# The experts of a mixture in native 4-byte matmuls on halves of 64 rows, without the split into high and low parts

## The chip, the cores and the metric

The kernel runs as one program on one core of a Trainium2 chip. The metric is the device time of one execution in microseconds. The kernel before takes 3171.93 us (median of 3 runs, 3168.93 to 3176.34).

## The reference

The reference is a transformer piece of two blocks on 512 tokens of width 1024. The first block (2 layers of attention and a convolutional feed-forward part) and the mixers of the second are not touched by the change. Both layers of the second block end in a mixture of experts: 32 experts stand in 4 groups of 8, and each token takes the best group and the best 2 experts in it, so that there are 1024 rows (token, expert) per layer. An expert is a gate matrix and an up matrix of 1024x512 and a down matrix of 512x1024, in 4-byte numbers, 6 x 1 MiB = 6.291 MB. Cut to what matters:

```python
def hier_moe(h, wr_g, br_g, wr_e, br_e, w_gate, w_up, w_down):
    ...
    e_val, e_sel = lax.top_k(fine, TOP_E)
    gate = (p_top * jax.nn.softmax(e_val, axis=-1)).reshape(-1)
    counts = jnp.bincount(expert_id, length=N_EXPERTS)
    ...
    def expert_block(args):
        xb, e = args
        return (jax.nn.silu(xb @ w_gate[e]) * (xb @ w_up[e])) @ w_down[e]
    ...
x = x + g2[:, None, :] * hier_moe(h, moe_wr_g[i], ...)
```

The rows per expert follow from the inputs by the reference. First layer of the mixture: 21, 24, 57, 58, 18, 4, 1, 21, 1, 0, 0, 0, 0, 1, 0, 2, 25, 21, 1, 22, 14, 14, 28, 13, 96, 64, 79, 163, 11, 205, 0, 60. Second: 2, 82, 6, 32, 15, 8, 24, 9, 88, 35, 12, 38, 24, 39, 1, 47, 54, 193, 21, 7, 48, 170, 35, 28, 1, 0, 0, 2, 1, 0, 2, 0.

## The kernel before, in words

Each layer's experts are one phase (`expert_phase`, L2662). A chain of small DVE operations (`RouterChain`, L2359) ranks the rows and lays them into blocks of 128 rows, each of one expert; an expert with more than 128 rows has two blocks, one with none has none (expert 0 always has one). It writes `slot_token` (which token stands in which row), `block_table` (the expert of each block) and `block_rows` (rows in a block). With the counts above the first layer has 28 blocks and the second 30.

For a block, SP issues six loads of 1 MiB into raw places (`ExpertWeights.load`, L2647): two slots each of gate, up and down. There are twelve places. Only the six loads of expert 0 stand ahead of the table; the second block's are issued when it is set (L2732). GpSimd gathers the block's rows of 4 KB (L2793), 32, 64 or 128 of them by the count (`move_rows`). PE turns them with transposes (L2828). Since the matmuls of the experts run in a 4-byte type of reduced precision, every operand is split in two: ACT casts a slot of weights to its high part (L2923), DVE subtracts to get the low part (L2967), the rows likewise (L2929, L2975), and a product is three matmuls, high by high, high by low and low by high (`split_product`, L150 to L152), with the turned rows stationary and 512 columns of weights moving. A block has 24 such products, 72 matmuls. SiLU, the product of gate and up, a transpose of the hidden rows and the down product follow, one block later in the order; half of the result is multiplied by a gain on DVE (L2994), the other half in a later phase (`Combine`, L3044); SP stores 32, 64 or 128 rows of 4 KB (L2763). `block_steps` unrolls four blocks, loops over pairs of blocks and ends with three steps more.

After each of the two phases, tokens gather their two result rows (`Combine`) and the next phase starts: attention after the first, the final norm (`combine_final_phase`, L4138) after the second.

Of the kernel before, what the change touches and what calls it, by code (L numbers as in the profile page):

```python
# [6 lines left out]
F32 = mybir.dt.float32  # L7
# [7 lines left out]
P = 128  # L15
# [112 lines left out]
class Chain:  # L128
# [5 lines left out]
    def link(self, ins):  # L134
        self.n += 1
        ins.then_inc(self.sem, 1)
        self.eng.wait_ge(self.sem, self.n)
# [1508 lines left out]
SLOT_ROWS = P  # L1646
MAX_BLOCKS = -(-SEQ // SLOT_ROWS)

SPARE = (SEQ * TOP_E - 1) // (SLOT_ROWS + 1)
BLOCKS = -(-(EXPERTS + SPARE) // 2) * 2  # L1650
LEAST_PAIRS = SEQ * TOP_E // SLOT_ROWS // 2
# [26 lines left out]
def constant_parts_2():  # L1678
    parts = {}
    parts["ones"] = np.ones((P, P), np.float32)  # L1680
    parts["before"] = (np.arange(P)[:, None] < np.arange(P)[None, :]).astype(np.float32)

    parts["bucket_start"] = np.tile(bucket_starts(), P // BUCKETS)[:, None].astype(np.float32)
    parts["tile_block"] = (np.arange(P)[:, None] // BUCKETS == np.arange(TT)[None, :]).astype(np.float32) * np.float32(HD_C ** 0.5)
    parts["index_e"] = np.broadcast_to(np.arange(EXPERTS, dtype=np.float32), (P, EXPERTS))
    parts["index_e_less"] = np.broadcast_to(np.arange(EXPERTS, dtype=np.float32) - EXPERTS, (P, EXPERTS))
    parts["index_block"] = np.broadcast_to(np.arange(BLOCKS, dtype=np.float32), (P, BLOCKS))
    parts["block_edge"] = np.broadcast_to(P * np.arange(BLOCKS + 1, dtype=np.float32), (P, BLOCKS + 1))
    parts["count_edge"] = np.broadcast_to(P * np.arange(MAX_BLOCKS, dtype=np.float32), (P, MAX_BLOCKS))
    parts["index_row"] = np.broadcast_to(np.arange(P, dtype=np.float32), (P, P))  # L1690
    parts["token_number"] = (1 + np.tile(np.arange(TT)[None, :] * P, (1, TOP_E)) + np.arange(P)[:, None]).astype(np.float32)
    return parts
# [666 lines left out]
class RouterChain:  # L2359


    def __init__(self, nc, ph, G, router, whole, late, early):

        self.nc, self.G, self.router = nc, G, router
        pairs = TOP_E * TT
        room = [late] + list(early)
        used = [0] * len(room)

        def kept(*shape):

            return place(0, *shape)

        def passing(*shape):

            n = int(np.prod(shape))
            return place(next(r for r in (1, 2, 0) if room[r].shape[1] - used[r] >= n), *shape)

        def place(r, *shape):
# [3 lines left out]
            used[r] += n  # L2382
            names = "abc"[:len(shape)]
            return flat.rearrange(f"p ({' '.join(names)}) -> p {' '.join(names)}", **{x: m for x, m in zip(names, shape)})

        self.ends_at = kept(BLOCKS, EXPERTS)
        self.ptop, self.diff, self.dexp, self.dsum, self.dinv = [kept(TT, 1) for _ in range(5)]
        self.block_end, self.valid, self.block_exp = [kept(n, 1)[:, :, 0] for n in (EXPERTS, BLOCKS, BLOCKS)]
        self.row = kept(pairs, 1)
        self.half, self.pairs = kept(1), kept(1)  # L2390
        self.pair_used = self.block_exp
        self.hot = whole[0]
        self.reached = passing(pairs, BLOCKS + 1)
        flat = whole[1].rearrange("p k n -> p (k n)")
        self.value = flat[:, 0:pairs * BLOCKS].rearrange("p (a b) -> p a b", b=BLOCKS)
        self.prod = passing(TOP_E, TT * EXPERTS)
        self.oh = passing(TOP_E, TT, EXPERTS)
        self.L = router.logits
        self.fine, self.eq, self.val, self.base = [passing(TT, EXPERTS) for _ in range(4)]
        self.both = flat[:, pairs * BLOCKS:pairs * BLOCKS + TT * EXPERTS].rearrange("p (t e) -> p t e", e=EXPERTS)  # L2400
        self.sums = flat[:, pairs * BLOCKS + TT * EXPERTS:pairs * BLOCKS + TT * EXPERTS + 2 * P]
        self.more = passing(EXPERTS, MAX_BLOCKS)
        self.gval, self.geq, self.gpen, self.other, self.gexp = [passing(TT, GROUPS) for _ in range(5)]
        self.gmax, self.gsum, self.gidx = [passing(TT, 1) for _ in range(3)]
        self.top = [passing(TT, 1) for _ in range(2)]
        self.idx = [passing(TT, 1) for _ in range(2)]
        self.n_blocks, self.block_start = passing(EXPERTS, 1)[:, :, 0], passing(EXPERTS, 1)[:, :, 0]
        self.blk, self.local = passing(pairs, 1), passing(pairs, 1)
        self.token = passing(BLOCKS, 1)[:, :, 0]
# [11 lines left out]
        self.marked = ph.sem("marked")  # L2421
        self.counted = ph.sem("counted")
        self.table_set = ph.sem("table_set")
        self.rows_set = ph.sem("rows_set")
        self.RANK, self.LIST, self.COUNT = [G["ps"][b] for b in (4, 5, 0)]

    def on_tensor(self, pe):
        nc, c2 = self.nc, self.G["c2"]
# [12 lines left out]
        for k in range(TOP_E):  # L2441
            pe.wait_ge(self.placed, k + 1)
            for n in range(TT):
                last = nc.tensor.matmul(self.LIST[:, 0:BLOCKS], rounded(self.hot[:, TT * k + n, :]), rounded(self.value[:, TT * k + n, :]),
                                        start=(k == 0 and n == 0), stop=(k == TOP_E - 1 and n == TT - 1))
        last.then_inc(self.listed, 1)
        pe.wait_ge(self.marked, 1)
        nc.tensor.matmul(self.COUNT[:, 0:BLOCKS], c2["ones"], self.valid[:, :], start=True, stop=True).then_inc(self.counted, 1)

    def on_scalar(self, act, first_weight):  # L2450
# [4 lines left out]
        first_weight()  # L2455
# [3 lines left out]
    def on_vector(self, dve, before_rank, before_list):  # L2459
# [3 lines left out]
        link = self.chain.link  # L2463
        E = EXPERTS
        all3 = lambda a: a[:, :, :]
        spread = lambda a, n: a.to_broadcast([P, TT, n])
        rows = lambda a, n: a.rearrange("p (o n) -> p o n", o=1).to_broadcast([P, TT, n])
        order = c2["index_e_less"]
        coarse = self.L[:, :, 0:GROUPS]
        link(V.tensor_reduce(all3(self.gmax), coarse, AX_X, ALU.max))  # L2470
# [9 lines left out]
        for k in range(TOP_E):  # L2480
# [6 lines left out]
            if k == 0:  # L2487
# [9 lines left out]
        count = self.RANK[:, TT * E:(TT + 1) * E].rearrange("p (e o) -> p e o", o=1)  # L2497
        link(V.tensor_tensor(all3(self.more), count.to_broadcast([P, E, MAX_BLOCKS]),
                             c2["count_edge"].rearrange("p (o m) -> p o m", o=1).to_broadcast([P, E, MAX_BLOCKS]), ALU.is_gt))
        link(V.tensor_reduce(self.n_blocks[:, :], all3(self.more), AX_X, ALU.add))  # L2500
        link(V.tensor_scalar(self.n_blocks[:, 0:1], self.n_blocks[:, 0:1], 1.0, None, ALU.max))
        link(V.tensor_tensor_scan(self.block_end[:, :], c2["ones"][:, 0:E], self.n_blocks[:, :], 0.0, ALU.mult, ALU.add))
        link(V.tensor_tensor(self.block_start[:, :], self.block_end[:, :], self.n_blocks[:, :], ALU.subtract))
        link(V.scalar_tensor_tensor(all3(self.base), rows(self.block_start[:, :], E), float(P),
                                    self.RANK[:, 0:TT * E].rearrange("p (t e) -> p t e", t=TT), ALU.mult, ALU.add))
        link(V.tensor_tensor(all3(self.prod), all3(self.base).rearrange("p t e -> p (t e)").rearrange("p (o n) -> p o n", o=1).to_broadcast([P, TOP_E, TT * E]),
                             self.oh[:, :, :, :].rearrange("p k t e -> p k (t e)"), ALU.mult))
        N = TOP_E * TT
        link(V.tensor_reduce(all3(self.row), all3(self.prod).rearrange("p k (t e) -> p (k t) e", t=TT), AX_X, ALU.add))
        link(V.tensor_tensor(all3(self.reached), all3(self.row).to_broadcast([P, N, BLOCKS + 1]),  # L2510
                             c2["block_edge"].rearrange("p (o b) -> p o b", o=1).to_broadcast([P, N, BLOCKS + 1]), ALU.is_ge))
        link(V.tensor_reduce(all3(self.blk), self.reached[:, :, 1:], AX_X, ALU.add))
        link(V.scalar_tensor_tensor(all3(self.local), all3(self.blk), -float(P), all3(self.row), ALU.mult, ALU.add))
        link(V.tensor_tensor(rounded(all3(self.value)), self.reached[:, :, 0:BLOCKS], self.reached[:, :, 1:], ALU.subtract))
        link(V.tensor_tensor(rounded(all3(self.value)), all3(self.value),
                             c2["token_number"].rearrange("p (n o) -> p n o", o=1).to_broadcast([P, N, BLOCKS]), ALU.mult))
        for k in range(TOP_E):
            at = slice(TT * k, TT * (k + 1))
            V.tensor_tensor(rounded(self.hot[:, at, :]), c2["index_row"].rearrange("p (o n) -> p o n", o=1).to_broadcast([P, TT, P]),
                            self.local[:, at, :].to_broadcast([P, TT, P]), ALU.is_equal).then_inc(self.placed, 1)  # L2520
        before_list()
        dve.wait_ge(self.listed, 1)
        listed = self.LIST[:, 0:BLOCKS]
        link(V.tensor_scalar(self.token[:, :], listed, 1.0, 0.0, ALU.subtract, ALU.max))
        V.tensor_copy(G["slot_token"][:, :], self.token[:, :]).then_inc(self.slots_ready, 1)
        V.tensor_scalar(self.valid[:, :], listed, 0.5, None, ALU.is_gt).then_inc(self.marked, 1)
        link(V.tensor_tensor(all3(self.ends_at), self.block_end[:, :].rearrange("p (o e) -> p o e", o=1).to_broadcast([P, BLOCKS, E]),
# [22 lines left out]

class Step:

# [1739 lines left out]
```

## Time and profile before

| what | value |
|---|---|
| median of 3 runs | 3171.93 us (3168.93 to 3176.34) |
| profiled execution, its span | 3178.1 us |
| busy in the span: PE, DVE, ACT, POOL | 2937.9, 2439.7, 1415.8, 414.1 us |
| moved by DMA | 667.28 MB, 210 GB/s over the span |
| first phase of experts, first load issued to next phase's first DMA | 1633.98 to 2168.97 us |
| second phase of experts, the same | 2577.87 to 3146.93 us |

The profiled execution has its own time only as its span: 3178.1 us, 6.2 us above the median of the runs. In the rows below, a group's row has the busy time, the mean ns of one instruction, and behind the second bar the idle time before it with what ended that; a row of the timeline has start, duration, engine, line and operands; a row of windows has the stretch, each engine's busy time with its count of instructions, the granted clock of TensorE, the share of the DMA engines and what they moved.

### The profile page before, as it was taken

What the parts mean: (1) busy time and instruction counts of PE and PEld (TensorE: products, weight loads), DVE (VectorE), ACT (ScalarE), POOL (GpSimd) and SP (SyncE); (2) the same over time, 40 slices, a digit from 0 to 9 for tenths busy, and PEclk for the clock granted to TensorE, in tenths of its full rate; (3) what the DMA queues carried; (4) which work ended last, traced back from release to release, by engine and by line L of the source; (5) the groups of instructions that cost most, each with busy time, mean ns of one, the idle gap of its engine ahead of it and who ended that gap; (6) DMA issues with size and microseconds to landing.
All of it is one profiled execution on the core that took longest, in us unless ns stands there. A gap on an engine that the chain in (4) does not pass through costs nothing. (4 is left out here: it accounts for less than half of the span.)

```text
span 3178.1 us, 40659 instructions
## 1 busy us (share of the span) xinstructions
PE 2937.9 (92%) x14090; PEld 2355.2 (74%) x14090; DVE 2439.7 (77%) x2679; ACT 1415.8 (45%) x1696; POOL 414.1 (13%) x245
## 2 busy tenths in 40 slices
PE   9988999999989999969979999995999979999995
PEld 7767888877777878736767888884765768888884
DVE  5575898565567996576978999996577679999996
ACT  1242221022323110172337777773426337777774
POOL 0010113301101113200000000001324000000001
PEclk9998999999989999989989999997999989999997
DMA  5142765332325663174249999984213259999994
GB/s 185 54 166 77 240 209 165 106 128 90 146 93 164 222 199 106 53 207 115 83 173 382 382 370 375 386 339 154 93 51 125 89 212 387 381 382 381 389 385 152
DMA packets 346651, 667.28 MB, mean 210 GB/s; under 512 B 22032, under 2 KB 138748, under 8 KB 338316
## 3 DMA queue, kind: packets, MB, share of 16 engines
q1 hardware_dynamic: 339756, 642.60, 57.0%
q0 software_dynamic: 6752, 22.81, 2.1%
q8 instruction: 85, 1.39, 0.2%
q14 instruction: 58, 0.48, 0.0%
HBM read 612.22 MB, written 53.13 MB: 209 GB/s over the span
## 5 line engine op out<-in xcount | busy, mean ns | idle before, releaser
L2967 DVE TENSOR_TENSOR expert_w_low<-expert_w_raw,expert_w_high 128x2048 fp32r<-128x2048 f32 x290 | 663.2, 2288 | 58.0 <-ACT expert_w_high L2923 56.5
L2923 ACT CAST expert_w_high<-expert_w_raw 128x2048 fp32r<-128x2048 f32 x290 | 554.9, 1915 | 196.9 <-PE bank L152 180.3
L150 PE MATMUL bank<-expert_w_high,expert_x_high 128*128 128x512 f32 x928 | 379.7, 409 | 6.5 <-DVE expert_w_low L2967 4.3
L150 PE MATMUL bank<-first_XH,first_w_high 128*128 128x512 f32 (+1 forms) x944 | 369.8, 392 | 0.0
L152 PE MATMUL bank<-expert_w_high,expert_x_low 128*128 128x512 f32 x928 | 365.3, 394 | 0.0
L151 PE MATMUL bank<-expert_w_low,expert_x_high 128*128 128x512 f32 x928 | 364.1, 392 | 0.0
L151 PE MATMUL bank<-first_XL,first_w_high 128*128 128x512 f32 (+1 forms) x944 | 363.4, 385 | 0.0
L152 PE MATMUL bank<-first_XH,first_w_low 128*128 128x512 f32 (+1 forms) x944 | 363.1, 385 | 0.0
L230 DVE TENSOR_TENSOR first_w_low<-first_w_raw,first_w_high 128x2048 fp32r<-128x2048 f32 (+2 forms) x94 | 287.1, 3054 | 3.2
L228 DVE CAST first_w_high<-first_w_raw 128x2048 fp32r<-128x2048 f32 (+2 forms) x94 | 111.6, 1187 | 161.6 <-PE bank L152 136.6
L1469 ACT ACTIVATE ffn_conv<-bank,ffn_taps 128x512 f32<-128x512 f32 x88 | 68.5, 780 | 361.8 <-PE bank L152 361.8
L2793 POOL DMA_INDIRECT expert_x_rows<-h_rows,slot_token x58 | 68.4, 1179 | 1123.8 <-PE bank L2828 855.5
L150 PEld LDWEIGHTS bank<-first_XH,first_w_high 128*128 128x128 f32 x944 | 179.7, 190 | 44.3 <-issue 9.6
L151 PEld LDWEIGHTS bank<-first_XL,first_w_high 128*128 128x128 f32 x944 | 179.5, 190 | 37.0 <-issue 2.9
L150 PEld LDWEIGHTS bank<-expert_w_high,expert_x_high 128*128 128x128 f32 x928 | 175.8, 189 | 39.9 <-DVE expert_w_low L2967 5.4
L152 PEld LDWEIGHTS bank<-first_XH,first_w_low 128*128 128x128 f32 x944 | 179.4, 190 | 34.8
L152 PEld LDWEIGHTS bank<-expert_w_high,expert_x_low 128*128 128x128 f32 x928 | 175.4, 189 | 38.6
L151 PEld LDWEIGHTS bank<-expert_w_low,expert_x_high 128*128 128x128 f32 x928 | 176.3, 190 | 31.9
L150 PE MATMUL bank<-expert_w_high,expert_hidden_high 128*128 128x512 f32 x464 | 182.1, 393 | 5.0 <-DVE expert_hidden_low L2980 5.0
L151 PE MATMUL bank<-expert_w_low,expert_hidden_high 128*128 128x512 f32 x464 | 181.8, 392 | 0.0
L152 PE MATMUL bank<-expert_w_high,expert_hidden_low 128*128 128x512 f32 x464 | 181.7, 392 | 0.0
L2967 DVE TENSOR_TENSOR expert_w_low<-modulation,expert_w_high 128x2048 fp32r<-128x2048 f32 x58 | 133.0, 2293 | 14.7 <-ACT expert_w_high L2923 14.0
(551 smaller groups left out, 5900.4 us busy)
## 6 DMA issues: line engine op xcount, KB each, us to landing
expert_w_raw<-in_moe_w_gate_dram SPq DMA_DIRECT2D x116, 1024.0 KB, 11.0
expert_w_raw<-in_moe_w_up_dram SPq DMA_DIRECT2D x116, 1024.0 KB, 13.6
expert_w_raw<-in_moe_w_down_dram SPq DMA_DIRECT2D x58, 1024.0 KB, 14.0
modulation<-in_moe_w_down_dram SPq DMA_DIRECT2D x58, 1024.0 KB, 14.4
ffn_mod_w<-in_ada_w_dram SPq DMA_DIRECT2D x48, 1024.0 KB, 4.9
first_w_raw<-in_w_up_dram SPq DMA_DIRECT2D x88, 512.0 KB, 6.4
first_w_raw<-in_w_down_dram SPq DMA_DIRECT2D x22, 1024.0 KB, 4.8
first_w_raw<-in_w_in_dram SPq DMA_DIRECT2D x20, 1024.0 KB, 5.0
```

The costliest lines, as they stand in the source:

```text
L150: nc.tensor.matmul(out, rounded(st[0]), rounded(mv[0]), start=start, stop=False)
L151: nc.tensor.matmul(out, rounded(st[0]), rounded(mv[1]), start=False, stop=False)
L152: return nc.tensor.matmul(out, rounded(st[1]), rounded(mv[0]), start=False, stop=stop)
L228: self.nc.vector.tensor_copy(rounded(high), raw).then_inc(self.high, 1)
L230: self.nc.vector.tensor_tensor(rounded(low), raw, high, ALU.subtract).then_inc(self.split, 1)
L1469: nc.scalar.activation(conv[:, i % 6, :], ps[i % BANKS][:, :], ACT.Identity, bias=taps[:, 3, ch:ch + 1], scale=taps[:, 2, ch:ch + 1]).then ...
L2793: pool.indirect_dma_start(xg[e % 2][0:rows, :], None, G["h_dram"][:, :], bass.IndirectOffsetOnAxis(ap=G["slot_token"][0:rows, e:e + 1], ax ...
L2923: nc.scalar.copy(rounded(high[:, part_of(e, n), :]), weights.place(place)).then_inc(w_high, 1)
L2967: nc.vector.tensor_tensor(rounded(low[:, part_of(e, n), :]), weights.place(place), high[:, part_of(e, n), :], ALU.subtract).then_inc(w_spl ...
```

## The change

The rows are laid out in halves of 64. A span is one expert with one half (narrow) or two (wide). There are three fixed narrow spans for experts 0, 1 and 2 (`FIRST`), then five times a wide and two narrow ones, then narrow ones; two spans wait at the end. Five wide spans are always run. By the counts above the first layer has 28 spans with 33 halves, the second 32 spans with 37 halves. All twelve loads of experts 0 and 1 stand ahead of the table, in own places. The weights are no longer split: a product is one 4-byte matmul with 64 turned rows stationary and 512 columns of the raw weights moving. Two such matmuls go to the two halves of the columns of the array, and so of the partitions of a bank: up below, gate above; of the down product the first 512 columns below, the others above. Gathers always move 64 rows, stores two times 64 rows of 2 KB. All results are multiplied by the gain when they leave PSUM, and `Combine` no longer does it. The table's chain on DVE has other and more steps, and waits for the rows' stores. The access patterns of the weights' loads are as before.

```diff
-SLOT_ROWS = P
...
+HALF = P // 2
+
+FIRST, WIDE = 3, 5
...
-            def up_slot(e, r):
...
-                    last = split_product(nc, gate_bank(e.parity, r // 2)[:, :], [x[:, e.parity, kk, :] for x in (xh, xl)], parts,
-                                         kk == 0, kk == KD - 1)
...
+            def up_part(s, part, ready, following):
+                for w in range(2):
+                    pe.wait_ge(loaded[weights.place(s.parity, 2 * part + w)], s.loads())
+                for h in s.halves:
...
+                    for k in range(KU):
+                        kk = KU * part + k
+                        for w in range(2):
...
+                            out = up_bank(h)[HALF * (1 - w):HALF * (2 - w), :]
+                            last = nc.tensor.matmul(out, xT[:, h.parity, kk, :], weights.view(s.parity, 2 * part + w)[:, k, :],
+                                                    start=(kk == 0), stop=(kk == KD - 1))
...
+            def step(n, j=None, last=False, end=False):
...
+                if to_up is not None:
+                    sp.wait_ge(first_used, this.at(-1))
+                    for r in range(2):
+                        weights.load(sp, r, this.parity, to_up)
+                    sp.wait_ge(up_done, before.halves[0].at())
+                    for r in range(2, UP):
+                        weights.load(sp, r, this.parity, to_up)
+                if to_down is not None:
+                    sp.wait_ge(down_done, Span(n - 2, j).halves[0].at())
+                    for r in range(UP, PLACES):
+                        weights.load(sp, r, before.parity, to_down)
+                    store(Span(n - 3, j))
...
-        nc.scalar.copy(rounded(high[:, part_of(e, n), :]), weights.place(place)).then_inc(w_high, 1)
...
+                        nc.vector.tensor_tensor(y[:, h.parity, :], down_bank(h)[:, :], gain[:, :], ALU.mult).then_inc(y_done, 1)
...
-        self.nc.vector.tensor_tensor(u[:, 0:BANK], u[:, 0:BANK], self.gate_row, ALU.mult).then_inc(self.gated, 1)
```

SP at the start of the first phase, before: six loads of expert 0 with the store of the last rows (`h_rows`) between, then the read of the table (L2732), then the second block's loads.

```order
L2647 DMA expert_w_raw<-in_moe_w_gate_dram 128x4x512 x2
L2647 DMA expert_w_raw<-in_moe_w_up_dram 128x4x512
L2727 DMA h_rows<-conv_mix_gate_c 128x1024
L2647 DMA expert_w_raw<-in_moe_w_up_dram 128x4x512
L2647 DMA expert_w_raw<-in_moe_w_down_dram 128x2x1024 x2
L2732 TENSOR_LOAD block_table
```

SP at the same place, after the change.

```order
L2753 DMA h_rows<-conv_mix_gate_c 128x1024
L2658 DMA expert_w_raw<-in_moe_w_up_dram 128x4x512
L2658 DMA expert_w_raw<-in_moe_w_gate_dram 128x4x512
L2658 DMA expert_w_raw<-in_moe_w_up_dram 128x4x512
L2658 DMA expert_w_raw<-in_moe_w_gate_dram 128x4x512
L2658 DMA expert_w_raw<-in_moe_w_up_dram 128x4x512
L2658 DMA expert_w_raw<-in_moe_w_down_dram 128x2x1024 x4
L2658 DMA expert_w_raw<-in_moe_w_gate_dram 128x4x512
L2658 DMA expert_w_raw<-in_moe_w_up_dram 128x4x512
L2658 DMA expert_w_raw<-in_moe_w_gate_dram 128x4x512
L2658 DMA expert_w_raw<-in_moe_w_up_dram 128x4x512
L2722 TENSOR_LOAD block_table
```

The loads of expert 1 (four up and gate slots, two down slots) and the four up and gate slots of expert 2 now stand ahead of the first read of the table; those of expert 2 wait until span 0 has freed its places.

PE in the steady order, before: three matmuls of a product, four transposes of the next block's rows (`expert_x_rows`), three matmuls of the next product.

```order
L152 MATMUL bank<-expert_w_high,expert_x_low 128x512
L2828 MATMUL bank<-ident,expert_x_rows 128x128 x4
L150 MATMUL bank<-expert_w_high,expert_x_high 128x512
L151 MATMUL bank<-expert_w_low,expert_x_high 128x512
L152 MATMUL bank<-expert_w_high,expert_x_low 128x512
```

PE after the change, one narrow span: eight matmuls of gate and up on the first four tiles of the inner dimension, four transposes of the earlier span's hidden rows, eight matmuls more, eight transposes of the next rows, eight matmuls of the earlier span's down product.

```order
L2823 MATMUL bank<-expert_w_raw,expert_x_turned 64x512 x8
L2832 MATMUL bank<-ident,expert_hidden 128x64 x4
L2823 MATMUL bank<-expert_w_raw,expert_x_turned 64x512 x8
L2799 MATMUL bank<-ident,expert_x_rows 128x64 x8
L2849 MATMUL bank<-expert_w_raw,expert_hidden_turned 64x512 x8
```

Where 72 matmuls of 128 rows stood for a block, 24 of 64 rows stand for a half, and they read the raw places directly.

## Rows read from the trace of the kernel before

**Rows 1.** Windows: busy time by engine in a late stretch of each expert phase.

```profile
2640.00:3060.00 420.00, 420.00 (x1993) 348.15 (x1992) 392.38 (x262) 329.21 (x261) 28.12 (x24) 1.00 1.04 385
1760.00:2120.00 360.00, 359.19 (x1700) 297.34 (x1700) 336.34 (x224) 282.21 (x224) 22.33 (x19) 1.00 1.03 380
```

**Rows 2.** Timeline of PE, first expert phase, around the transposes of two successive blocks.

```profile
1801.88 0.39 PE L152 MATMUL bank<-expert_w_high,expert_x_low 128*128 128x512 f32 x1
1802.11 0.60 PE L2828 MATMUL bank<-ident,expert_x_rows 128*128 128x128 f32 x4
1802.46 0.48 PE L150 MATMUL bank<-expert_w_high,expert_x_high 128*128 128x512 f32 x1
...
1819.84 0.60 PE L2828 MATMUL bank<-ident,expert_x_rows 128*128 128x128 f32 x4
```

**Rows 3.** Groups by line: the ACT cast of the experts' weights.

```profile
L2923 ACT CAST expert_w_high<-expert_w_raw 128x2048 fp32r<-128x2048 f32 x290 | 554.9, 1915 | 196.9 <-PE bank L152 180.3 <-DMA expert_w_raw<-in_moe_w_gate_dram 7.2 <-DMA h_rows<-conv_mix_gate_c 4.7
```

**Rows 4.** DMA issues of the page: count, KB each, median us from issue to landing.

```profile
expert_w_raw<-in_moe_w_gate_dram SPq DMA_DIRECT2D x116, 1024.0 KB, 11.0
...
y_rows<-expert_y SPq DMA_DIRECT2D x10, 512.0 KB, 4.5
y_rows<-expert_y SPq DMA_DIRECT2D x35, 128.0 KB, 4.0
...
y_rows<-expert_y SPq DMA_DIRECT2D x13, 256.0 KB, 5.0
```

**Rows 5.** The page's rate of the DMA engines in 40 slices of 79.5 us.

```profile
GB/s 185 54 166 77 240 209 165 106 128 90 146 93 164 222 199 106 53 207 115 83 173 382 382 370 375 386 339 154 93 51 125 89 212 387 381 382 381 389 385 152
```

**Rows 6.** Windows: ten microseconds of the first loads, before the first expert matmul.

```profile
1640.00:1650.00 10.00, 3.02 (x14) 2.80 (x14) 9.52 (x21) 5.18 (x4) 0.08 (x1) 0.50 1.04 401
```

**Rows 7.** Timeline of SP's DMA issues at the ends of both expert phases.

```profile
1633.98 0.97 SPq L2647 DMA_DIRECT2D expert_w_raw<-in_moe_w_gate_dram  x2
...
1655.10 1.13 SPq L2647 DMA_DIRECT2D expert_w_raw<-in_moe_w_gate_dram  x2
...
2142.71 23.43 SPq L2763 DMA_DIRECT2D y_rows<-expert_y  x3
2168.97 0.37 SPq L3398 DMA_DIRECT2D attn_room<-in_norm_g_dram  x1
...
2577.87 1.00 SPq L2647 DMA_DIRECT2D expert_w_raw<-in_moe_w_gate_dram  x2
...
3121.60 23.25 SPq L2763 DMA_DIRECT2D y_rows<-expert_y  x3
3146.93 0.38 SPq L4152 DMA_DIRECT2D final_gain<-in_final_norm_g_dram  x1
```

**Rows 8.** Timeline of PE: eight native 4-byte matmuls of 512 columns (two records each).

```profile
1474.08 7.04 PE L1924 MATMUL bank<-conv_mix_u_b,conv_mix_diagonal_taps 128*128 128x512 f32 x16
1480.55 0.80 PE L150 MATMUL bank<-conv_XH,conv_w_high 128*128 128x512 f32 x1
```

**Rows 9.** Timeline of PE: matmuls on four and on two column tiles.

```profile
385.10 1.06 PE L1397 MATMUL bank<-ffn_mod_sum,ffn_ones 128*32 128x512 f32 x8 [0.71 <-DVE ffn_mod_sum L1522]
...
1363.94 0.38 PE L3258 MATMUL bank<-bias_norm_steps_reached,bias_norm_step_parts 128*64 128x512 bf16 x1
1363.96 0.38 PE L3258 MATMUL bank<-bias_norm_steps_signed,bias_norm_step_parts 128*64 128x512 bf16 x1
1364.16 0.38 PE L3258 MATMUL bank<-bias_norm_steps_reached,bias_norm_step_parts 128*64 128x512 bf16 x1
```

**Rows 10.** Operations of L3044: duration ns min/median/max, first and last start.

```profile
L3044 DVE TENSOR_TENSOR final_y_rows<-final_y_rows,modulation x4: 691/691/691, 3156.7 to 3169.5; 128x512 f32<-128x512 f32 x4
```

**Rows 11.** Weight loads of L3258 with 64 columns: duration ns min/median/max.

```profile
L3258 PEld LDWEIGHTS bank<-bias_norm_steps_reached,bias_norm_step_parts x270: 106/110/178, 1359.6 to 1434.0; 128*64 128x64 bf16 x135
```

**Rows 12.** Windows: two earlier stretches in which PE is busy in part.

```profile
900.00:920.00 20.00, 13.23 (x53) 10.66 (x54) 14.93 (x18) 4.59 (x9) 0.00 (x0) 0.66 0.35 124
960.00:980.00 20.00, 14.97 (x112) 14.77 (x112) 11.89 (x15) 7.13 (x12) 0.58 (x2) 0.91 0.00 1
```

More of the change, by code:

```diff
@@ L2400, in __init__ @@
[L2400 to L2409, printed above, removed]
+        now = lambda *shape: place(0, *shape)
+        then = lambda *shape: place(1, *shape)
+        self.L = router.logits
+        self.ptop, self.diff, self.dexp, self.dsum, self.dinv = [now(TT, 1) for _ in range(5)]
+        self.oh, self.prod = now(TOP_E, TT, EXPERTS), now(TOP_E, TT * EXPERTS)
@@ new lines, in __init__ @@
+        self.rest, self.n_wide, self.wide_end, self.wide, self.gap_wide, self.second, self.gap, self.n_narrow = [now(EXPERTS) for _ in range(8)]
+        self.wide_at, self.narrow_at = [now(EXPERTS + 1) for _ in range(2)]
+        self.more_wide, self.more = now(EXPERTS, WIDE_OF_ONE), now(EXPERTS, NARROW_OF_ONE)
+        self.row, self.half_of, self.local = [now(N, 1) for _ in range(3)]
+        self.ends_at = then(WIDE + NARROW, EXPERTS)
+        self.reached, self.value, self.hot = then(N, HALVES + 1), then(N, HALVES), then(N, HALF)
@@ new lines, with __init__, at, loads @@
+class Span:
+    def __init__(self, n, j=None):
+        self.n, self.j = n, j
+        self.parity = n % 2
+        k, place = divmod(n - FIRST, 3)
+        self.wide = FIRST <= n < FIRST + 3 * WIDE and place == 0
+        wides = min(max(0, k + (place > 0)), WIDE)
+        first = n + wides
+        if n < FIRST:
+            rows = [n]
+        elif self.wide:
+            rows = [FIRST + 2 * k, FIRST + 2 * k + 1]
+        else:
+            rows = [FIRST + 2 * WIDE + n - FIRST - wides]
+        self.halves = [Half(first + i, row, j) for i, row in enumerate(rows)]
+    def at(self, plus=0):
+        return self.n + plus if self.j is None else self.j * 2 + (self.n + plus)
+    def loads(self):
+        here = 16 * (self.n // 2 + 1)
+        return here if self.j is None else self.j * 16 + here
@@ L2618, with walk @@
+def walk(eng, further, step):
+    for n in range(FIXED):
+        step(n)
+    more = further()
+    with eng.Fori(0, FURTHER) as j:
+        with eng.If(more > j):
+            for odd in range(2):
+                step(FIXED + odd, j)
+    for odd in range(2):
+        step(FIXED + odd, more, last=(odd == 1))
+    step(FIXED + 2, more, end=True)
+    return more
+UP_SLOTS, DOWN_SLOTS = 4, 2
 PLACES = UP_SLOTS + DOWN_SLOTS
@@ L2916, in _ @@
+            chain.on_tensor(pe)
+            rows_ready(Span(0).halves[0])
+            turn_rows(Span(0).halves[0])
+            walk(pe, further(pe), step)
         @block.scalar
         def _(act):
[L2918 to L2923 removed]
```

695 lines of the change are left out of this document (296 added, 399 removed).

## The prediction

> **What bounds the kernel now.** I read the windows of the two expert phases first, since the change touches little else. In both stretches PE is busy for all of the time but 0.81 of 780 us, at full granted clock, and the DMA engines' share is 1.03 and 1.04 with 380 and 385 GB/s [rows 1]. So two resources stand at their limit at once, and the question is which of them gives the pace. The timeline of PE shows matmuls 0.23 us apart and the transposes of two successive blocks 17.73 us apart [rows 2]; 72 matmuls are some 16.5 us of that and the transposes the rest, so PE's own work fills the period. The groups by line say the same from the other side: ACT, which casts the weights as they land, waited 180.3 us for PE and 7.2 us for gate slots from DMA [rows 3]. PE sets the pace, and DMA is within a per cent or two of it: a slot of 1 MiB lands 11.0 us after issue [rows 4], while alone it would take 2.7 us at 385 GB/s. Taking work off PE therefore brings only what DMA leaves.
>
> **Bytes.** This is the term on which the forecast rests. An expert's weights are 6.291 MB and are loaded once per block before, once per span after. By the counts of the reference there are 28 and 30 blocks before and 28 and 32 spans after. (The stores show the 58 blocks: 10, 13 and 35 of 512, 256 and 128 KB [rows 4].) A half gathers 64 rows of 4 KB and stores as many, 0.524 MB. First phase: 28 x 6.291 + 33 x 0.524 = 193.4 MB. Second: 32 x 6.291 + 37 x 0.524 = 220.7 MB. Sum 414.1 MB; before it was 58 x 6.291 = 364.9 MB and, with gathers by count, some 26 MB more, 391 MB. So the change moves 6% more bytes, most of it in the second phase, where two spans were added: the fixed narrow first spans cut an expert that would have filled a wide one, and a fifth wide span runs without need.
>
> **The rate.** Before, 380 and 385 GB/s include the gathers and stores [rows 1]. I take 385 for the changed kernel, the higher of the two since PE held back both. From above: while only weights were loaded and no expert matmul ran, 401 GB/s [rows 6]. From below: one slice inside the first phase stands at 370 [rows 5]. I choose 385 as the nearest row, with gathers and stores in it. A term for the order of loads (gate, up, gate, up where it was gate, gate, up, up) is bounded by the same rows and taken as nothing, since shapes and strides of every load stay.
>
> At 385 the phases need 193.4 / 0.385 = 502.4 us and 220.7 / 0.385 = 573.3 us, a narrow span 6.815 / 0.385 = 17.70 us, a wide one 7.34 / 0.385 = 19.06 us.
>
> **Is PE then hidden?** Eight native 4-byte matmuls of 512 columns took from 1474.08 to the next at 1480.55, less a first of some tenths: (7.04 - 0.59) / 15 records = 0.43 us, two records a matmul, 0.86 us [rows 8] (0.59 is the duration of a single one of these records). Two column tiles run at once in this kernel: 64-column tiles start 0.02 us apart and the next pair 0.22 us later, with 512 columns each; four 4-byte tiles of 32 columns, one matmul each, take 1.06 us in all, which four in a row at 0.86 could not [rows 9]. So a pair costs 0.86 us. A half has 8 pairs of gate and up and 4 pairs of down, 10.3 us, and 12 transposes at 0.35 / 4 = 0.09 us [rows 2], 1.1 us: 11.4 us. A narrow span is 11.4 against 17.70 us of DMA; a wide and two narrow 45.6 against 54.5. PE is hidden if both assumptions hold, and its cover is 6.3 us a narrow span and 8.9 us in three. Should neither tile run beside the other, the bound is 1.72 us a pair. What a change between 64-column tiles and transposes costs no row shows; with four in a narrow span it would have to be 1.6 us each before it tells. The removed cast and subtract on ACT and DVE (1.9 and 2.3 us a slot) lay beside PE and bring nothing by themselves; DVE keeps three operations on 512 columns or less a half, 2.1 us at 0.69 each [rows 10], and ACT two.
>
> The queues: SP issues loads in the order of the spans, waits for the first half of span n-2's gate and up, then for the rest, then for the down product of span n-3, and stores stand last. Behind a blocked wait stands the next span's load; with 12 places a whole span (17 us of DMA) is queued ahead, and PE's 11.4 us end long before. So SP's waits cost nothing as long as PE is hidden. GpSimd's gathers follow straight on, two buffers ahead.
>
> **Start.** Twelve loads are issued before the table instead of six: 12.6 MB at 401 GB/s [rows 6] last 31 us from 1634 to 1665. Before, the second block's loads came at 1655.10 [rows 7], when the table was set, and DMA sagged after the first. The new chain on DVE is longer (I count on 3 us); span 0's first half of gate and up is used at about 1666, and only then is a place free. So up to 6 us of DMA gap per phase, or none; I take 2 us for ramp and gap together.
>
> **End.** The last stores' bytes, 1.4 us, are in the sum but run in the tail. Behind the last down slot come two pairs of matmuls (1.7), the multiplication by the gain (0.7 [rows 10]), and the store's 4.0 us for 128 KB [rows 4]: 6.4 us.
>
> **Sum.** First phase: 2.0 + 502.4 - 1.4 + 6.4 = 509.4 against 2168.97 - 1633.98 = 535.0 [rows 7]: -25.6. Second: 580.3 against 3146.93 - 2577.87 = 569.1 [rows 7]: +11.2. `Combine`: four multiplications of 0.69 us stood in DVE's last chain [rows 10]; three of them lie on it, -2.1, and one after the first phase, -0.7. Net -17.2 us: 3178.1 becomes 3160.9 by the profiled execution, and on the median of the runs, 6.2 below it, 3171.9 - 17.2 = 3154.7, say 3155. A GB/s more or less is 2.8 us. 401 gives -42.9 more, 3112; 370 gives +43.6, 3198. Break-even is at 379.
>
> **Rivals.** (A) Weight loads in view: two tiles need four weight loads a pair, 0.11 us each by rows that have 64 columns [rows 11]. If each stopped the array, a pair would be 0.86 + 0.44 = 1.30 us, a half 16.7, still under 17.70, but three spans 66.8 against 54.5: +12.3 x 10 such triples = 123, 3278. Against it: in the pairs of two tiles 0.22 us apart [rows 9] the loads take no time of their own, and native matmuls followed at 0.43 us [rows 8] with loads between them. The Trainium skill speaks for it: TensorE: Matmul & The Clock Gate, section Part 3, "What overlaps and what doesn't", says that a weight load overlaps matmuls in flight only when the row group differs, and both tiles here span all rows. By that rule the time would be 3278; the trace disagrees so far, with 0.22 us a pair, but in 2-byte numbers. Chance 0.06.
>
> (B) The tiles run one after the other in 4-byte numbers: a half is 12 x 1.72 + 1.1 = 21.7 us, above any DMA period; 33 and 37 halves make 716 and 803 us instead of 502 and 573, +443, 3598. For it: the pairs at 0.22 us are 2-byte; against it: the 1.06 us of the four 4-byte tiles [rows 9]. Chance 0.05.
>
> (C) Slower by transfers: the 6% of bytes added are paid at a rate lower than before. The place is the DMA engines in both phases; more of their work is now gathers and stores of 64 rows whatever the count, and stores in rows of 2 KB instead of 4. From 379 GB/s down the kernel is slower; at 370 [rows 5] 3198. For it: the first phase's window had only 380 [rows 1], though PE held it. Chance 0.20.
>
> (D) Faster by transfers: with PE out of the way and DVE and ACT no longer reading each slot twice, the loads run as in the stretch before the matmuls, at 395 to 401 [rows 6]: 3112. Against it: gathers and stores stand between. Chance 0.15.
>
> (E) The clock: PE will be busy 0.65 to 0.84 of the time instead of all of it. A stretch with 15.0 of 20 us busy had a granted clock of 0.91, one with 13.2 of 20 had 0.66 [rows 12]; between 1.0 and 0.5 (2.4 and 1.2 GHz) the mean decides. Below 45.6 / 54.5 = 0.84 in the wide part PE comes through; at 0.75 three spans take 60.8, +6.3 x 10 = 63, 3218. Chance 0.05.
>
> **How the numbers follow.** The forecast case (380 to 394 GB/s, PE hidden) has 0.49: 3130 to 3169 about 3155. With A 0.06, B 0.05, C 0.20, D 0.15, E 0.05 that is 1.00. A measurement of this kernel can tell some 0.2%, 6.3 us, from no change. Faster by more is all of D and the forecast case down to 381 GB/s: 0.57. Within it lies what is left of the forecast case and the upper part of C, 377 to 381 GB/s: 0.13. Slower: the rest of C, with A, B and E: 0.30. The range runs from the 401 case to a little beyond the 370 case, 3110 to 3205, leaving out A, B, E and the ends of C and D.
>
> **What would show it.** In the profile after: DMA share about 1.03 through both phases, 380 to 390 GB/s, and PE idle for a third of the time, waiting for the weights; pairs of matmuls 0.02 us apart and 0.86 us to the next; a first phase of some 509 us and a second of some 580. The steps are wrong if PE is busy throughout (A, B), if the granted clock falls under 0.84 in the wide part (E), if the rate leaves 380 to 390 (C, D), or if a gap in the DMA row of more than 6 us stands at about 1665.

## The result, and the profile after

The changed kernel takes 3189.62 us (median of 4 runs, 3185.22 to 3194.90) against 3170.43 us for the kernel before on the same chip; the ratio is 1.0056, interval [1.0041, 1.0070]. On another chip it was 1.0030 [1.0018, 1.0041]. So it is slower by 0.3 to 0.6%, 10 to 19 us by the medians, where 17 us of gain were forecast. The time lies in the stated range, on the other side of zero.

The profiled execution has a span of 3183.4 us, 5.3 above that of before. (It stands 6 us under its median and that of before 6 us over; executions of one kernel differ by some 10 us.) The two expert phases, from the first load to the next phase's first DMA, in SP's timeline of the changed kernel [against rows 7]:

```profile
1633.00 0.38 SPq L2658 DMA_DIRECT2D expert_w_raw<-in_moe_w_gate_dram  x1
...
2136.01 17.59 SPq L2728 DMA_DIRECT2D y_rows<-expert_y  x6
2155.80 0.37 SPq L3324 DMA_DIRECT2D attn_room<-in_norm_g_dram  x1
...
2562.16 0.38 SPq L2658 DMA_DIRECT2D expert_w_raw<-in_moe_w_gate_dram  x1
...
3133.97 18.47 SPq L2728 DMA_DIRECT2D y_rows<-expert_y  x6
3154.61 0.36 SPq L4078 DMA_DIRECT2D final_gain<-in_final_norm_g_dram  x1
```

They last 522.8 and 592.5 us; before it was 535.0 and 569.1, and 509.4 and 580.3 were forecast. The windows of the phases (columns as in [rows 1]):

```profile
1760.00:2120.00 360.00, 295.06 (x1416) 103.18 (x1416) 47.93 (x73) 22.82 (x48) 19.87 (x22) 0.91 1.03 378
2640.00:3060.00 420.00, 350.77 (x1674) 122.60 (x1670) 55.08 (x85) 26.58 (x56) 25.29 (x28) 0.92 1.04 381
...
2102.00:2111.00 9.00, 9.00 (x50) 3.33 (x48) 1.28 (x2) 0.97 (x2) 0.00 (x0) 1.00 0.63 236
...
3101.00:3110.00 9.00, 9.00 (x48) 3.26 (x47) 1.28 (x2) 0.97 (x2) 0.00 (x0) 0.96 0.76 292
```

The first two lines answer to [rows 1]: PE is no longer busy all the time, DMA is, at 378 and 381 GB/s, just where the forecast put its break-even (379). The last two lines show a hole that was not foreseen, 9 us near the end of each phase. The page's DMA issues show how full the queues are: a gate slot lands after 13.8 us where it was 11.0, and a store of 128 KB after 12.1 where it was 4.0 [rows 4].

```profile
expert_w_raw<-in_moe_w_gate_dram SPq DMA_DIRECT2D x120, 1024.0 KB, 13.8
...
y_rows<-expert_y SPq DMA_DIRECT2D x140, 128.0 KB, 12.1
```

PE does what was worked out. Its timeline in a narrow span:

```profile
1680.23 0.46 PE L2832 MATMUL bank<-ident,expert_hidden 64*128 64x64 f32 x4
1680.62 3.65 PE L2823 MATMUL bank<-expert_w_raw,expert_x_turned 128*64 128x512 f32 x16
1684.21 0.71 PE L2799 MATMUL bank<-ident,expert_x_rows 64*128 64x64 f32 x8
1684.85 3.65 PE L2849 MATMUL bank<-expert_w_raw,expert_hidden_turned 128*64 128x512 f32 x16
1688.33 1.89 PE L2823 MATMUL bank<-expert_w_raw,expert_x_turned 128*64 128x512 f32 x8
```

Sixteen records are eight matmuls or four pairs: 3.59 us from 1680.62 to the next row, 0.90 us a pair.

### The profile page after: what moved, and what is told of

The parts are those of the page before. It is cut to its first block and busy times, and to the rows that moved or that the text cites. A ratio compares the mean times of both kernels' runs of the same rounds, so it can differ in the third digit from the quotient of the medians.

```text
span 3183.4 us, 36064 instructions
## 1 busy us (share of the span) xinstructions
PE 2773.7 (87%) x13430; PEld 1805.1 (57%) x13430; DVE 1618.3 (51%) x2277; ACT 678.5 (21%) x1202; POOL 410.6 (13%) x257
## 3 DMA queue, kind: packets, MB, share of 16 engines
q0 software_dynamic: 7904, 26.74, 2.8%
## 5 line engine op out<-in xcount | busy, mean ns | idle before, releaser
L2823 PE MATMUL bank<-expert_w_raw,expert_x_turned 128*64 128x512 f32 x2240 | 566.3, 654 | 168.4 <-DMA expert_w_raw<-in_moe_w_up_dram 78.2
L2823 PEld LDWEIGHTS bank<-expert_w_raw,expert_x_turned 128*64 128x64 f32 x2240 | 171.5, 150 | 500.3 <-issue 430.3
L2849 PE MATMUL bank<-expert_w_raw,expert_hidden_turned 128*64 128x512 f32 x1120 | 254.0, 597 | 2.5 <-DMA expert_w_raw<-in_moe_w_down_dram 2.5
L2924 DVE TENSOR_TENSOR expert_y<-bank,expert_y_gain 128x512 f32<-128x512 f32 x70 | 48.4, 692 | 311.5 <-DMA y_rows<-expert_y 193.7
L2849 PEld LDWEIGHTS bank<-expert_w_raw,expert_hidden_turned 128*64 128x64 f32 x1120 | 75.7, 136 | 133.4 <-issue 124.0
L1577 POOL TENSOR_TENSOR ffn_hidden<-ffn_gate,ffn_conv 128x512 f32<-128x512 f32 x44 | 92.3, 2098 | 379.0 <-DVE ffn_conv L1511 379.0
L153 PE MATMUL bank<-first_w_high,ffn_hidden_high 128*128 128x512 f32 x352 | 139.6, 397 | 1.6 <-DVE first_w_low L233 1.6
L153 PE MATMUL bank<-first_w_high,first_XH 128*128 128x512 f32 x320 | 131.1, 410 | 10.5 <-PEq L119 9.7
L154 PE MATMUL bank<-first_w_low,ffn_hidden_high 128*128 128x512 f32 x352 | 139.2, 395 | 0.0
L155 PE MATMUL bank<-first_w_high,ffn_hidden_low 128*128 128x512 f32 x352 | 139.2, 395 | 0.0
## 6 DMA issues: line engine op xcount, KB each, us to landing
expert_w_raw<-in_moe_w_gate_dram SPq DMA_DIRECT2D x120, 1024.0 KB, 13.8
y_rows<-expert_y SPq DMA_DIRECT2D x140, 128.0 KB, 12.1
```

Of the source, the lines that this page charges most:

```text
L153: nc.tensor.matmul(out, rounded(st[0]), rounded(mv[0]), start=start, stop=False)
L154: nc.tensor.matmul(out, rounded(st[0]), rounded(mv[1]), start=False, stop=False)
L155: return nc.tensor.matmul(out, rounded(st[1]), rounded(mv[0]), start=False, stop=stop)
L1577: nc.gpsimd.tensor_tensor(H[:, j, :], gate[:, j % 2, :], conv[:, (2 * j + 1) % 6, :], ALU.mult).then_inc(glu_done, 1)
L2823: last = nc.tensor.matmul(out, xT[:, h.parity, kk, :], weights.view(s.parity, 2 * part + w)[:, k, :], start=(kk == 0), stop=(kk == KD - 1))
L2849: last = nc.tensor.matmul(down_bank(h)[HALF * c:HALF * (c + 1), :], hT[:, h.parity, kk, :], weights.view(s.parity, UP + r)[:, k, c * BANK: ...
```

## The experiments

Theory: both phases of the changed kernel are held by the DMA engines, and gathers, pieces and spans are paid there at their own prices. Main rival: PE, its clock or its waits hold them. "First" and "second" are the lengths of the two phases in the profiled execution of each run. Unless said otherwise an edit is to the changed kernel.

**Is PE hidden?** `x3_half_up`:

```diff
-                    for k in range(KU):
+                    for k in (0, KU - 1):
```

> The changed kernel with half of the gate and up matmuls left out (of four tiles of the inner dimension in each slot the first and the last). PE's work per half falls from 11.4 to about 8 us. Theory (held by the DMA engines): within 5 us of the changed kernel's 3190. Rival (PE, its granted clock of 0.91 or its bursts hold up the loads): 20 to 60 us faster.

Measured 3182.47 us, ratio 1.0018 [1.0007, 1.0028]; first 522.0, second 592.4, as in the changed kernel (522.8, 592.5). The median is 7 us lower, 2 more than the theory allowed; by the ratios it is 4 to 12 us, so a few us of PE are not excluded, but the rival's 20 are. The same window in the changed kernel and in this run:

```profile
1760.00:2080.00 320.00, 268.33 (x1296) 94.16 (x1296) 43.98 (x67) 20.89 (x44) 18.97 (x21) 0.92 1.04 381
...
1760.00:2080.00 320.00, 218.19 (x952) 74.11 (x952) 43.50 (x67) 20.86 (x44) 18.92 (x21) 0.79 1.04 381
```

PE is busy 218 instead of 268 of 320 us, and the rate and both phases stay: PE is hidden, its granted clock (0.79 here, 0.92 there) too.

**What a gather costs.** `x1_gather4`:

```diff
-                pool.indirect_dma_start(xg[h.parity][:, :], ...
+                rows = HALF if h.n < 2 else 4
+                pool.indirect_dma_start(xg[h.parity][0:rows, :], ...
```

> The changed kernel, but from the third half of a phase on a gather moves 4 rows instead of 64 (the other rows of the buffer are old ones, so the experts' results are left out of account). 66 gathers lose 0.246 MB each, 16.2 MB. Theory (the phases are held by the DMA engines, and a gather costs more than its bytes because the rate dips for two microseconds while it runs): by the bytes at 398 GB/s 41 us fall off, and if the dip goes with the rows, 0.62 us x 66 = 41 us more: 3190 becomes about 3108. If the dip belongs to the operation whatever its rows, only the bytes: about 3149. Rival (the phases are held by PE, its clock or the waits of PE for turned rows): no change, 3185 to 3190.

Measured 3125.81, ratio 0.9842 [0.9825, 0.9858]; 64 us gone, between the two sizes the theory allowed. First 492.4, 30.4 us less for 31 gathers: 0.98 us for 0.246 MB, 251 GB/s. Windows of 1 us show what happens, here in the changed kernel some 5 us after a gather was issued at 1889.33:

```profile
1893.00:1894.00 1.00, 1.00 (x8) 0.33 (x6) 0.38 (x1) 0.00 (x0) 0.00 (x0) 1.00 1.08 401
1894.00:1895.00 1.00, 1.00 (x6) 0.29 (x4) 0.00 (x0) 0.00 (x0) 0.00 (x0) 1.00 1.04 250
1895.00:1896.00 1.00, 1.00 (x6) 0.14 (x2) 0.00 (x0) 0.00 (x0) 0.00 (x0) 1.00 1.03 270
1896.00:1897.00 1.00, 1.00 (x12) 0.77 (x12) 0.00 (x0) 0.50 (x2) 0.00 (x0) 1.00 1.03 381
```

The share of the DMA engines stays above 1 while the rate falls by a third: a gather fills the engines with little. So a share near 1 doesn't say at what rate they could work. With 4 rows the dip is shorter or gone: of four gathers in this run from 1860 to 1916, one issued at 1881.66 still has one such microsecond behind it.

```profile
1885.00:1886.00 1.00, 1.00 (x6) 0.29 (x4) 0.69 (x1) 0.00 (x0) 0.00 (x0) 1.00 1.06 406
1886.00:1887.00 1.00, 1.00 (x8) 0.36 (x6) 0.00 (x0) 0.00 (x0) 0.00 (x0) 1.00 1.05 279
```

What a gather of 4 rows costs by itself was not measured, so a price scaled up from 60 rows is an estimate.

**What a store costs.** `x2_store4`:

```diff
-...h.first_row(), HALF), c * BANK:(c + 1) * BANK], y[HALF * c:HALF * c + HALF, h.parity, :]
+...h.first_row(), 4), c * BANK:(c + 1) * BANK], y[HALF * c:HALF * c + 4, h.parity, :]
```

> The changed kernel, but a store of a half moves two times 4 rows instead of two times 64 (the other rows of the result are left out). 70 halves lose 0.246 MB each, 17.2 MB. Theory (held by the DMA engines): at 398 GB/s 43 us fall off, 3190 becomes about 3147; if stores in rows of 2 KB are dearer than their bytes, as the gathers are, 3130 or less. Rival (held by PE, clock or waits): under 5 us, since the last stores' landing alone gets shorter.

Measured 3188.90, ratio 1.0042 [1.0025, 1.0059], which looks like the rival. But the page shows 124 loads of each kind of slot instead of 120: with rows left out of the first layer's results, the second layer routes other rows and has 62 spans. Only the first phase can be compared: 508.5, 14.3 us less for 33 halves, 0.43 us for 0.246 MB. A store is cheaper than its bytes at 398 GB/s (0.62), not dearer.

**Length of the pieces.** `x4_8k`:

```diff
-... .rearrange("o (k p) n -> p (o k) n", p=P)
+... .rearrange("o (p k) n -> p (o k) n", p=P)
...
-        return a[:, k * P:(k + 1) * P]
+        part, k = divmod(k, tiles)
+        return a[:, part * tiles * P:(part + 1) * tiles * P].rearrange("q (p k) -> q k p", k=tiles)[:, k, :]
```

> The changed kernel, but a partition of a weight slot takes four (gate, up) or two (down) neighbouring rows of the matrix, 8 KB in one piece instead of pieces of 2 or 4 KB; the turned rows and hidden rows take the features in the same order, so that the result is the same. Bytes and counts of loads as before. Theory (held by the DMA engines, whose rate depends on the length of the pieces: 2 KB pieces run at 388, 4 KB pieces at 408 GB/s in the trace): gate and up at 408 or more instead of 388 saves 0.53 us a span, 32 us for 60 spans; 3155, less if 8 KB goes beyond 408. Rival (the rate does not depend on the pieces): 3190 as the changed kernel.

Measured 3151.07, ratio 0.9925 [0.9909, 0.9942]: 38 us less than the changed kernel; first 505.4, second 573.4. The rate in a window from 1760 to 2080 is 397 instead of 381.

```profile
1760.00:2080.00 320.00, 290.24 (x1356) 112.73 (x1356) 44.82 (x69) 22.21 (x46) 19.81 (x22) 0.96 1.02 397
```

**What held the kernel before?** The same edit to it, `y1_before_8k`, with the columns of its transposes permuted alike:

```diff
-... xg[par][:, (KU * half + k) * P:(KU * half + k + 1) * P], ident)
+... xg[par][:, KU * half * P:KU * (half + 1) * P].rearrange("q (p k) -> q k p", k=KU)[:, k, :], ident)
...
```

> The kernel before with weight slots in pieces of 8 KB (a partition takes neighbouring rows of the matrix, rows and hidden rows are turned in the same order), nothing else. Theory (PE gives the pace of the kernel before, DMA stood a little below it): no change, within 6 us of the kernel before, where the same edit took 38 us off the changed kernel. Rival (DMA held the kernel before as well, and the change only swapped one DMA-held kernel for another with more bytes): 20 to 40 us faster.

Measured 3181.63, ratio 1.0021 [1.0011, 1.0031]: no gain, rather 6 us lost. The strided transposes may cost them: the weight load of one takes 210 ns at the median where it took 141 before. No run shows that alone. Its windows:

```profile
1760.00:2120.00 360.00, 360.00 (x1697) 302.29 (x1696) 334.44 (x223) 281.04 (x223) 21.02 (x19) 1.00 0.97 378
2640.00:3040.00 400.00, 400.00 (x1888) 335.96 (x1887) 371.95 (x247) 311.52 (x248) 24.50 (x22) 1.00 0.98 381
```

The rate is that of [rows 1], set by PE, while the DMA share falls below 1, and a gate slot lands after 6.8 us where it was 11.0 [rows 4]. With PE busy for all of both windows and cheaper loads of no use, the kernel before was held by PE, not by DMA. `y2_before_high` asks how far below it DMA stood:

```diff
-                    last = split_product(nc, gate_bank(e.parity, r // 2)[:, :], ...
+                    last = nc.tensor.matmul(gate_bank(e.parity, r // 2)[:, :], rounded(xh[:, e.parity, kk, :]), rounded(parts[0]), ...
...
```

> The kernel before with only the first of the three matmuls of an expert's product, and a DVE subtraction over 64 of 2048 columns (the low parts are left out of the results); blocks, loads, gathers and stores stay. PE is then busy for less than half of a period, so this is the time that DMA sets for 128-row blocks with moves by count. Theory: 58 blocks at 16.4 us of weights, 13.2 MB of gathers at 251 GB/s and as many of stores at 570, 951 + 53 + 23 = 1027 us, and some 24 us of starts and ends, against 1104 us of the two phases: 50 us faster, 3125 or so; the changed kernel's 65 us above that are the two added spans (33 us), the moves of 64 rows whatever the count, and the empty turns. Rival (the transfers of the kernel before are no cheaper than those of the changed one, and PE and DMA stand equal): within 10 us of the kernel before.

Measured 3114.87, ratio 0.9815 [0.9799, 0.9831]; first 502.8, second 540.4, together 61 us under the kernel before; the median is 10 us under the forecast. DMA in its windows:

```profile
1760.00:2120.00 360.00, 222.94 (x746) 150.91 (x745) 97.18 (x228) 287.41 (x228) 16.29 (x18) 0.80 1.04 391
2640.00:3040.00 400.00, 253.25 (x826) 170.96 (x825) 108.41 (x253) 316.90 (x254) 19.75 (x22) 0.77 1.04 389
```

So blocks of 128 with moves by count could run at 389 to 391 GB/s at least. (No run made the transfers of y2 cheaper, so that they set its time is argued from full queues, a gate slot landing after 14.1 us; the edit also takes work off DVE, which was busy for 336 of 360 us [rows 1].) Freeing PE was worth 60 us with them, but not by the rate alone. The first phase closes like this, two windows before and one in y2:

```profile
2130.00:2140.00 10.00, 10.00 (x46) 8.28 (x45) 9.05 (x8) 8.09 (x7) 0.00 (x0) 1.00 0.60 212
2140.00:2169.00 29.00, 22.13 (x94) 17.64 (x92) 16.82 (x12) 12.25 (x12) 0.00 (x0) 0.93 0.13 46
...
2120.00:2134.00 14.00, 6.09 (x15) 3.60 (x14) 3.12 (x6) 5.56 (x7) 0.00 (x0) 0.62 0.25 84
```

Against 385 GB/s, the close before lacks 30 us of transfer, since PE works off the last blocks while DMA runs dry; that of y2 lacks 11. The second phases close alike, 30 and 13. By this estimate some 36 of the 61 us are the shorter ends and some 25 the rate.

**The empty turns.** `x5_exact_loop`:

```diff
-    with eng.Fori(0, FURTHER) as j:
-        with eng.If(more > j):
+    with eng.If(more > 0):
+        with eng.Fori(0, more) as j:
```

> The changed kernel, whose loop over further pairs of spans now runs as often as there are pairs (3 and 5) instead of 17 times with a test in each turn. Theory: in the changed kernel's trace SP spends some 8 us on the empty turns after the last pair, in each phase, and the rate falls to 236 and 292 GB/s for 9 us; that is 3.4 and 2.2 us of lost transfer, so 5 to 7 us come back: about 3184. Rival (the loads in flight cover it, as the first forecast had it): no change, 3190.

Measured 3185.74, ratio 1.0027 [1.0016, 1.0038], against 1.0056 and 1.0030 for the changed kernel. The hole is gone (400 and 406 GB/s at its place), but the first phase is only 0.4 us shorter and the second 0.8, and the rate in the hundreds of microseconds ahead was 1 to 2 GB/s lower in that execution, and the 37 us behind the place ran at 372 instead of 396. That the empty turns make the hole is shown; what they cost, between nothing and 9 us, is not settled.

**What a span costs.** The changed kernel again on another chip, with one wide span more in each phase (`FIRST, WIDE = 3, 6`, `x7_wide6`):

> The changed kernel once more, for a comparison on the same chip with the two below: ratio to the kernel before 1.0056 as at first, all theories.

> The changed kernel with six wide spans instead of five, which gives 29 and 33 spans (28 and 32) and 35 and 39 halves (33 and 37): one idle wide span more in each phase. Theory (a span is paid in DMA time, 16.4 us for its weights and 1.5 us for a half): 2 x (16.4 + 3.0) = 39 us more, about 3229. Rival (a span without rows hides behind the others, so that the two spans that the change added in the second phase do not explain its loss): within 10 us of the changed kernel.

Measured 3187.99 for the changed kernel, ratio 1.0030, with second phase 596.3; 3231.47 with the added spans, ratio 1.0173 [1.0156, 1.0190]. That is 43 us for two idle wide spans: none of it is hidden.

**Gathers by count.** `x8_gather_by_count` keeps the raw list of tokens as `slot_mark` and asks whether its 33rd row is filled:

```diff
+                filled = pool.value_load(G["slot_mark"][HALF // 2:HALF // 2 + 1, h.row:h.row + 1], min_val=0, max_val=SEQ)
+                with pool.If(filled > 0):
+                    move(HALF)
+                with pool.If(filled <= 0):
+                    move(HALF // 2)
```

> The changed kernel, but a half with at most 32 rows is gathered with 32 rows, as the kernel before did (38 of the 70 gathers); everything else stays. Theory (a gather costs DMA time in proportion to its rows, 0.246 MB at 251 GB/s by the run with 4 rows): 38 x 0.131 MB = 5.0 MB, 20 us: about 3170, the time of the kernel before. Rival (a gather costs the same with 32 rows as with 64): 3185 to 3190.

Measured 3160.36, ratio 0.9941 [0.9925, 0.9958]: 28 us less than the changed kernel, and the loss against the kernel before is turned. The gathers that shrank are 40, not 38: the queue of the gathers moved 5.24 MB less (21.50 instead of 26.74), 40 times 0.131 MB, since two more halves than in the run below are empty. So each gave 0.69 us, more than the 0.52 of a price in proportion to the rows. The rate is 386 in the windows from 1760 to 2060 and from 2680 to 3040.

**All together.** `x6_all` has the edits of x4, x5 and x8, and `FIRST, WIDE = 3, 4`.

> The changed kernel with pieces of 8 KB, the exact loop, four wide spans instead of five (29 and 31 spans, 33 and 35 halves), and gathers of 32 rows where a half has at most 32 (38 of the 68). Theory (each part is paid in DMA time): 3151 of the run with pieces of 8 KB, less 6 for the loop, 3 for two halves, and 38 x 0.131 MB at 251 GB/s = 20 us: about 3122. Rival (with 8 KB pieces PE is the limit in the wide part and the rest is lost): 3140 to 3151.

Measured 3104.56, ratio 0.9786 [0.9769, 0.9804]: some 70 us faster than the kernel before and 17 us under the forecast, at 403 GB/s in both phases, a higher rate than in either kernel:

```profile
1760.00:2060.00 300.00, 267.17 (x1254) 104.91 (x1252) 42.08 (x64) 20.27 (x42) 18.41 (x21) 0.97 1.02 403
2680.00:3040.00 360.00, 314.98 (x1442) 122.03 (x1440) 48.01 (x73) 22.80 (x47) 20.25 (x23) 0.95 1.02 403
```

## Why the prediction was wrong

The mechanism was right (DMA holds the changed kernel, PE is hidden, 6% more bytes are moved) and the sign was wrong. The step that failed is the rate, the term on which the sum hung; smaller terms then carried the time past that of before.

*What bounds the kernel.* That PE gave the pace is shown by y1. That DMA stood "within a per cent or two" was read from a share of 1.03, which does not show it; y2, with 389 to 391 GB/s instead of 380 and 385, puts it at 1 to 3% in the steady stretches, nearly as said. The sentence that taking work off PE brings only what DMA leaves was right; with blocks of 128 it leaves 61 us, more than half of them at the ends of the phases.

*Bytes.* 120 loads of each kind of slot and 140 stores are the 60 spans and 70 halves counted.

*The rate: the step that failed.* "I choose 385 as the nearest row, with gathers and stores in it." The stretches with gathers run at 380. Only the last 37 us of each phase, in which POOL issues no gather any more, come to 396 and 397. Windows of the changed kernel through both phases (the two holes between stand above):

```profile
1633.00:1641.00 8.00, 1.43 (x6) 1.35 (x6) 7.19 (x30) 2.11 (x4) 0.00 (x0) 0.57 0.97 341
1641.00:1670.00 29.00, 9.87 (x44) 5.01 (x46) 14.76 (x47) 2.52 (x3) 4.13 (x3) 0.53 1.04 365
1670.00:2102.00 432.00, 365.61 (x1770) 128.79 (x1768) 58.32 (x89) 28.15 (x59) 27.10 (x30) 0.92 1.04 380
...
2111.00:2148.00 37.00, 27.91 (x127) 9.75 (x125) 4.04 (x6) 2.31 (x5) 0.00 (x0) 0.86 1.03 396
2148.00:2156.00 8.00, 2.98 (x14) 0.64 (x10) 0.69 (x1) 0.20 (x1) 0.00 (x0) 1.00 0.32 81
2562.00:2570.00 8.00, 1.43 (x6) 1.35 (x6) 6.79 (x28) 2.11 (x4) 0.00 (x0) 0.53 0.98 338
2570.00:2600.00 30.00, 11.00 (x52) 5.52 (x54) 15.19 (x48) 2.52 (x3) 4.06 (x3) 0.56 1.04 368
2600.00:3101.00 501.00, 416.91 (x2002) 146.53 (x2000) 66.19 (x101) 32.01 (x67) 30.71 (x34) 0.93 1.04 380
...
3110.00:3147.00 37.00, 28.42 (x134) 10.12 (x132) 4.04 (x6) 2.31 (x5) 0.00 (x0) 0.91 1.04 397
3147.00:3155.00 8.00, 2.82 (x13) 0.49 (x9) 0.69 (x1) 0.00 (x0) 0.00 (x0) 0.88 0.31 81
```

Over the 933 us of the two long stretches, 380 instead of 385 is 12.1 us, of the 25.6 us by which both phases are longer than forecast. The phases before held 58 gathers, 35 of them of 32 rows; after there are 70 of 64. Priced by the runs (an estimate in proportion to the rows), a gather of 64 rows is 0.98 x 0.262 / 0.246 = 1.05 us where the sum had 0.262 MB / 385 = 0.68: 25.5 us too little for 70. A store is 0.46 where the sum had 0.68: 15.4 us too much. The difference, 10 us, is most of the 12. The changed order of the loads, taken as nothing, was not run alone.

The rate alone does not turn the sign: at 380 for all bytes the sum gives 3169, still no slower than before. Rival C named the right place (moves of 64 rows whatever the count), and x8 bears it out; it blamed the stores in rows of 2 KB as well, which x2 refutes. That its 3198 lies near the measured 3190 is luck, since that price belongs to 370 GB/s. It had 0.20 and should have had more: in the trace of before a gather issued at 1933.49 is followed, 6 us later, by a microsecond at 252 GB/s with a share of 1.05.

*Is PE hidden?* Yes (x3). 0.90 us a pair against 0.86. PE was idle for 16 to 18% of the two windows instead of a third, with the clock at 0.91 and 0.92. Rival B is refuted by the row at 1680.62. So is A: the loads of weights (0.137 us, 64 columns, median of the changed kernel) take hardly any time (0.04 us a pair at most) between matmuls of 4-byte numbers on two tiles. The rule of the Trainium skill that spoke for A (TensorE: Matmul & The Clock Gate, Part 3, "What overlaps and what doesn't") doesn't hold for these tiles: 0.90 us a pair, not 1.30.

*The queues.* "SP's waits cost nothing" holds but for the loop's empty turns, which the sum did not have: 9 us at 236 and 292 GB/s are 3.5 and 2.2 us of transfer. Unforeseen, and free here, is a wait of DVE, whose multiplication by the gain needs a place that an earlier store has left; stores land late behind the loads, and the next rows' copy stands behind it. The waits of the changed kernel from 1700 to 2100 (engine, line, what for; sum, times, longest):

```profile
DVE expert_y L2924 <- DMA y_rows<-expert_y: 98.8, 10, 17.2
...
PE bank L2823 <- DVE expert_x_turned L2907: 29.7, 4, 8.5
```

PE's slack takes it: while PE stood still for such a copy, the DMA engines moved 393, 406 and 395 GB/s (windows of 1 us from 1872 to 1875).

*Start, end, bytes left out, Combine.* The windows above, each priced at 385 GB/s, account for the rest of the 25.6 us (an estimate, since the rates are rounded). The starts take 2.4 and 2.3 us where 2.0 were booked. The holes are 5.7. The last loads at 396 and 397 give 2.2 back. The ends, 8 us at 81 GB/s, are 6.3 each where 5.0 were booked. And the windows hold some 1.5 MB a phase more than the weights, gathers and stores that were counted, in the first phase two stores of rows (0.52 MB each, issued at 1631.89 and 1640.06) among them: some 7 us that the sum left out. With the 12.1 that makes 26. Whether the holes are paid in full is open (x5). The phases between and after are 4.9 us shorter, where 2.8 were forecast, and the first begins 1.0 sooner, which leaves the profiled span 22.5 us above the forecast 3160.9. The other 12 of the 35 us between 3155 and 3190 are the spread of executions: the profiled one stood 6 us above its median before, and 6 us below it after.

*D and E.* With these pieces 396 and 397 came only behind the last gather, as D's own counter-argument has it (gathers and stores stand between); x6 has 403 through both phases with longer pieces and smaller gathers. The granted clock was 0.91 and 0.92, as feared in E, but x3 at 0.79 shows that it costs nothing.

Why slower at all: y2 marks what 128-row blocks with moves by count take when PE does not hold them. The changed kernel needs 20.0 us more in the first phase with the same 28 spans, and 52.1 us more in the second, with two spans more. Two idle wide spans cost 43 us in x7, and 40 gathers of 64 instead of 32 rows cost 28 us in x8. So the change gained 61 us by freeing PE and gave 72 back in transfers.

## What to carry to other kernels

When the bound moves to transfers, price each kind of transfer by itself (loads by length of piece, gathers by rows, stores), from windows of 1 us about single ones; a mean rate carries the old mix with it. A DMA share of 1 and full queues don't prove that DMA holds a kernel: a test that makes transfers cheaper (y1) or takes the other engine's work away (x3) does. Look at the ends of a phase too: there an engine that holds the pace works on while the other runs dry, some 30 us in each phase of the kernel before. And a layout that cuts PE's work is worth little if it adds loads: count spans and rows moved first.

## What the runs showed of the hardware that was not expected

Slots in pieces of 8 KB raise the rate of a stretch of loads and gathers from 381 to 397 GB/s. Sixty rows of 4 KB less in a gather save 0.98 us of transfer time (251 GB/s), and 32 rows less save 0.69, so the price is not quite in proportion to the rows; with no gather the changed kernel's loads ran at 396 and 397 GB/s. A store of 64 rows in two halves costs some 0.46 us (an estimate from 60 rows of it), less than its bytes at the rate of the loads.
